# One decoder layer on eight cores: all tokens and memory tokens first, gates and short conv late

## The chip, the cores and the metric

The kernel runs on the eight cores of one Trainium2 chip. Every core runs the same program and computes its own 64 of the 512 output rows; the cores exchange nothing. The time is that of the slowest core in microseconds, measured on the device. The engines of a core are TensorE (PE, its weight loads PEld), VectorE (DVE), ScalarE (ACT), GpSimd (POOL) and SyncE (SP), which here only issues transfers.

## The reference, cut to what matters

One layer works on `x` of 512 tokens by 1024 features and on 256 memory tokens, all in fp32:

```python
xn = rmsnorm(x, g_mix); proj = xn @ w_in
b_a, c_a, h_a, q, k, v, qi, ki, wi, qm, gate_logits = split(proj)
y_a = (b_a * causal_dwconv(c_a * h_a, conv_a_w)) @ w_a_out                  # short conv
y_b = dsa_attention(rmsnorm(q), rmsnorm(k), v, qi, ki, wi) @ w_b_out        # 8 heads, the 128 best keys
km, vm = split(rmsnorm(mem, g_mem) @ w_mem_kv)
y_m = softmax(rmsnorm(qm) @ rmsnorm(km).T * s) @ vm @ w_m_out               # 4 heads, memory
gates = sigmoid(gate_logits)                                                # three per channel
x = x + (gates[0] * y_a + gates[1] * y_b + gates[2] * y_m) @ w_o
up = causal_dwconv(rmsnorm(x, g_ffn) @ w_up, conv_f_w); gate, val = split(up)
return x + (silu(gate) * val) @ w_down
```

The keys of each row come from an indexer: a score of every key over 8 small heads, and then the 128 highest scores are kept, found eight at a time in 16 rounds.

## The kernel before

**Rows.** A core has 68 rows of its own: 64 output rows and 4 rows ahead of them that the two causal convolutions need. Keys, values (`k`, `v`), memory keys and values (`km`, `vm`) and the indexer key are needed for all tokens, so each core computes them whole. Everything else (`q`, `qi`, `qm`, the short conv's `c`, `h`, `b`, the gates `ga`, `gy`, `gm` of the branches short conv, sparse attention and memory, the output weights `wa`, `wy`, `wm` and `wo`, and the feed-forward part `up`, `down`) is computed for the own rows alone.

**Panels.** The weights are read as panels of 1 MB (128 partitions by 2048 fp32) in the order of the list `panels`. SyncE loads them in that order, each into a buffer `raw`; a load that waits for its buffer holds up all that come after it. Before TensorE uses a panel it is split in two: ScalarE copies it to `whi` in the rounded type fp32r (L825, two pieces of 1024 columns), and VectorE or GpSimd writes the rest, `raw - whi`, to `wlo` (L1022 on VectorE, L643 on GpSimd, two pieces). Each product is then three fp32r matmuls (L1156 to L1158: high by high, low by high, high by low). There are four split buffers, so the split of panel p+4 can begin when TensorE has used panel p. The even `up` panels are the exception: `whole()` names them, and TensorE reads them from `raw` as plain fp32.

**Order.** `plan()` writes one list of steps by hand: products, splits, norms, turns (transposes on TensorE), indexer heads `idx`, rounds `topk`, and for each of the ten attention units (8 heads of the sparse attention, 2 pairs of memory heads) the steps `score`, `exp`, `normalise`, `turn p` and `av`. Every engine walks the same list and does its own part of each step in that order. `later(n, ...)` puts a step behind the n-th next product, and `at_unit` says at which panels the units' scores stand. In each engine's queue order is strict: an instruction that waits holds what follows.

Before the change the own rows' panels stand between those of all tokens. Behind `v` 0 come `c`, `v` 1, `h`, `b`, `qm`, `ga`, `wa`, and `km`, `vm` stand among `gy` and `gm`, with the attention units beside them. The merge is `merged = (1+ga)*ya`, then `+ (1+gy)*yb` and `+ (1+gm)*ym` (L912 and L916 on VectorE), half by half. Each half is transposed (turn `mg`), split into `mT_hi` (ScalarE) and `mT_lo` (VectorE, L939), and multiplied by `wo`. `wo`'s result is added to `x2`, and the feed-forward part follows, with 11 pairs of `up` and 12 `down`.

**Who makes `wlo`.** Up to panel `ga` 1 GpSimd makes the second piece of a panel, and both pieces of five panels (`POOL_ALONE`); after that VectorE makes all but the very last.

**Buffers.** There are four `raw` buffers from the start and five more (`FURTHER`), each from one named panel on, when its memory is free.

The functions that the change touches, and what calls them:

## Time and profile before

| | us |
|---|---|
| median of 3 runs | 342.81 (340.88 to 347.63) |
| the profiled execution's own time | 342.01 |
| its span, slowest core (core 1) | 340.2 |
| spans of the eight cores | 336.1 to 340.2 |
| busy: PE, DVE, ACT, POOL | 297.9, 264.5, 201.0, 84.2 |
| mean granted TensorE clock of the cores | 0.963 to 0.972 |
| HBM read | 84.70 MB |

The span is the time from the first to the last instruction of the core; the execution's own time has 1.8 us more around it. A busy share is an average over stages that have different limits, so the stages are read one by one: indexer and top-k from about 55 to 123 us, attention units and gates from 121 to 212 us, `wo` from 223 to 236 us, and then the feed-forward part to the end.

### The profile page before, as it was taken

What the parts mean: (1) busy time and instruction counts of PE and PEld (TensorE: products, weight loads), DVE (VectorE), ACT (ScalarE), POOL (GpSimd) and SP (SyncE); (2) the same over time, 40 slices, a digit from 0 to 9 for tenths busy, and PEclk for the clock granted to TensorE, in tenths of its full rate; (3) what the DMA queues carried; (4) which work ended last, traced back from release to release, by engine and by line L of the source; (5) the groups of instructions that cost most, each with busy time, mean ns of one, the idle gap of its engine ahead of it and who ended that gap; (6) DMA issues with size and microseconds to landing.
All of it is one profiled execution on the core that took longest, in us unless ns stands there. A gap on an engine that the chain in (4) does not pass through costs nothing.

```text
span 340.2 us, 5270 instructions; the slowest of 8 cores (336.1 to 340.2 us)
## 1 busy us (share of the span) xinstructions
PE 297.9 (88%) x1986; PEld 235.4 (69%) x1986; DVE 264.5 (78%) x416; ACT 201.0 (59%) x330; POOL 84.2 (25%) x61
## 2 busy tenths in 40 slices
PE   0599599799999985899999999989999899999954
PEld 0499585597986532366687976546899888888832
DVE  0683484977999999999956657995569888888993
ACT  1777494936547581985757467752555455555741
POOL 2005397581969991011020000000000000000020
PEclk9999969899999998599999999999999999999997
DMA  6977966553379977578696388939999999999601
GB/s 120 308 263 205 311 249 234 190 196 125 118 262 312 313 240 268 218 237 297 235 325 224 144 272 301 353 101 309 326 335 330 339 327 339 348 348 340 236 2 31
DMA packets 15818, 85.31 MB, mean 251 GB/s; under 512 B 1516, under 2 KB 4716, under 8 KB 6576
## 3 DMA queue, kind: packets, MB, share of 16 engines
q1 hardware_dynamic: 15160, 82.78, 72.5%
q0 software_dynamic: 416, 2.10, 1.9%
q8 instruction: 16, 0.26, 0.3%
q10 hardware_dynamic: 216, 0.09, 0.1%
q14 instruction: 10, 0.08, 0.1%
HBM read 84.70 MB, written 0.26 MB: 250 GB/s over the span
## 4 chain that ended last, share of the span: by engine, by line
PE 40%; DVE 34%; ACT 9%; DMA 8%; issue 6%; SPq 2%; POOL 0%; ACTq 0%; DVEq 0%
DVE wlo L1022 17%; PE bank L1156 10%; PE bank L1158 9%; PE bank L1157 9%; DMA x_feat<-x_features 5%; ACT whi L825 5%; DMA row_feat<-row_features 3%; DVE taps L1125 2%; PE bank L1194 2%; PE bank L1377 2%; PE bank L1175 2%; DVE score L1055 2%; PE bank L1398 1%; DVE work L1064 1%; DVE taps L1127 1%
## 5 line engine op out<-in xcount | busy, mean ns | idle before, releaser
L1022 DVE TENSOR_TENSOR wlo<-raw,whi 128x1024 fp32r<-128x1024 f32 (+2 forms) x105 | 129.7, 1272 | 17.2 <-ACT whi L825 16.6
L825 ACT ACTIVATE whi<-raw 128x1024 fp32r<-128x1024 f32 (+2 forms) x128 | 124.5, 1025 | 8.6 <-DMA raw<-panel 6.0
L643 POOL TENSOR_TENSOR wlo<-raw,whi 128x1024 fp32r<-128x1024 f32 (+2 forms) x23 | 59.0, 2587 | 96.7 <-ACT whi L825 96.7
L1194 PE MATMUL bank<-x_t,raw 128*128 128x66 f32 x352 | 54.5, 252 | 1.6 <-DVE wlo L1022 1.0
L1194 PEld LDWEIGHTS bank<-x_t,raw 128*128 128x128 f32 x352 | 51.5, 190 | 2.0 <-issue 1.1
L1156 PE MATMUL bank<-whi,xn_hi 128*128 128x256 f32 x128 | 38.1, 297 | 12.7 <-DVE wlo L1013 12.7
L1156 PE MATMUL bank<-whi,xo_hi 128*68 128x512 f32 (+2 forms) x112 | 42.6, 381 | 1.3 <-POOL wlo L643 1.1
L1158 PE MATMUL bank<-wlo,xo_hi 128*68 128x512 f32 (+2 forms) x112 | 41.7, 373 | 0.0
L1157 PE MATMUL bank<-whi,xo_lo 128*68 128x512 f32 (+2 forms) x112 | 41.6, 372 | 0.0
L1157 PE MATMUL bank<-whi,xn_lo 128*128 128x256 f32 x128 | 37.7, 295 | 0.0
L1158 PE MATMUL bank<-wlo,xn_hi 128*128 128x256 f32 x128 | 37.6, 294 | 0.0
L1156 PEld LDWEIGHTS bank<-whi,xn_hi 128*128 128x128 f32 x128 | 25.9, 202 | 13.2 <-issue 12.6
L1157 PEld LDWEIGHTS bank<-whi,xn_lo 128*128 128x128 f32 x128 | 25.8, 202 | 0.3
L1158 PEld LDWEIGHTS bank<-wlo,xn_hi 128*128 128x128 f32 x128 | 25.8, 202 | 0.0
L1156 PEld LDWEIGHTS bank<-whi,xo_hi 128*68 128x68 f32 (+1 forms) x112 | 16.7, 149 | 12.2 <-POOL wlo L643 2.2
L1208 PE MATMUL bank<-whi,xo_hi 128*66 128x256 f32 x80 | 25.1, 314 | 0.0
L1212 PE MATMUL bank<-whi,xo_lo 128*66 128x256 f32 x80 | 25.0, 312 | 0.0
L650 POOL TENSOR_TENSOR c_stats<-c_stats,m_half 128x8 f32<-128x8 f32 (+3 forms) x8 | 15.2, 1906 | 29.4 <-DVE c_stats L891 29.1
L1213 PE MATMUL bank<-wlo,xo_hi 128*66 128x256 f32 x80 | 22.4, 280 | 0.0
L810 ACT ACTIVATE silu<-conv 128x128 f32<-128x128 f32 x11 | 3.4, 312 | 31.9 <-DVE conv L1131 31.9
L1158 PEld LDWEIGHTS bank<-wlo,xo_hi 128*68 128x68 f32 (+1 forms) x112 | 16.6, 149 | 8.1
L1436 PE MATMUL bank<-whi,hl 128*128 128x512 f32 x44 | 18.6, 423 | 3.6 <-DVE hl L1142 3.6
(202 smaller groups left out, 563.4 us busy)
## 6 DMA issues: line engine op xcount, KB each, us to landing
raw<-panel SPq DMA_DIRECT2D x71, 1024.0 KB, 8.4
raw<-panel SPq DMA_DIRECT2D x4, 512.0 KB, 10.0
x_tok<-x SPq DMA_DIRECT2D x4, 512.0 KB, 9.1
raw<-panel SPq DMA_DIRECT2D x2, 592.0 KB, 9.5
x_feat<-x_features SPq DMA_DIRECT2D x2, 512.0 KB, 10.6
x_feat<-x_features SPq DMA_DIRECT2D x1, 1024.0 KB, 15.8
mem_feat<-mem_features POOLq DMA_DIRECT2D x1, 1024.0 KB, 8.1
mem_tok<-mem POOLq DMA_DIRECT2D x1, 1024.0 KB, 11.8
```

The lines of the kernel that those rows point to most:

```text
L643: pool.tensor_tensor(wlo[at][:, sl], raw[place[p]][:, sl], whi[at][:, sl], ALU.subtract)\
L650: pool.tensor_tensor(st[:, 16:16 + n], st[:, 8:8 + n], m_half[0:rows, 0:n], ALU.pow).then_inc(c_pow, 1)
L825: act.activation(whi[split_at[p] % N_SPLIT][:, sl], raw[place[p]][:, sl], ACT.Copy)\
L1022: dve.tensor_tensor(wlo[at][:, sl], raw[place[p]][:, sl], whi[at][:, sl], ALU.subtract)\
L1156: pe.matmul(o, a[0], b[0], start=start, stop=False)
L1157: pe.matmul(o, a[1], b[0], start=False, stop=False)
L1158: return pe.matmul(o, a[0], b[1], start=False, stop=stop)
L1194: return pe.matmul(ps[:, c * UPR:(c + 1) * UPR], w[:, k, c * P:(c + 1) * P], x2_t[:, k, :], start=start, stop=stop)
L1208: pe.matmul(tb[0:UPR, 0:COLS], x2_hi[:, k, :], w[0][:, k, :], start=k == 0, stop=False)
L1212: pe.matmul(tb[0:UPR, 0:COLS], x2_lo[:, k, :], w[0][:, k, :], start=False, stop=False)
L1213: last = pe.matmul(tb[0:UPR, 0:COLS], x2_hi[:, k, :], w[1][:, k, :], start=False, stop=k == KD - 1)
L1436: pe.matmul(s_bank[half][:, :], hl[:, k, :], w[0][:, c, at], start=k == 0, stop=False)
```

## The change

The list of panels is written anew: first all that all tokens and memory tokens need, then the gates, then the rest.

```diff
 def whole(panel):
-    return panel[0] == "up" and panel[1] % 2 == 0
+    return panel[0] == "up" and panel[1] % 2 == 0 or panel[0] == "ga"
...
-    panels = [("k", 0), ("k", 1), ("qi", 0), ("qi", 1), ("q", 0), ("q", 1), ("v", 0), ("c", 0), ("c", 1), ("v", 1),
-              ("h", 0), ("h", 1), ("b", 0), ("b", 1), ("qm", 0), ("qm", 1)]
-    panels += [("ga", i) for i in range(4)] + [("wa", 0), ("wa", 1), ("km", 0), ("gy", 0), ("gy", 1), ("km", 1)]
-    panels += [("gy", 2), ("gy", 3), ("vm", 0), ("vm", 1), ("gm", 0), ("gm", 1), ("wy", 0), ("gm", 2), ("gm", 3)]
-    panels += [("wm", 0), ("wy", 1), ("wm", 1)] + [("wo", i) for i in range(4)]
+    panels = [(kind, i) for kind in ("k", "qi", "q", "v", "qm", "km", "vm") for i in range(2)]
+    panels += [(kind, i) for kind in ("ga", "gy", "gm") for i in range(4)]
+    panels += [(kind, i) for kind in ("wy", "c", "h", "b", "wm", "wa") for i in range(2)] + [("wo", i) for i in range(4)]
...
-    at_unit = [("ga", 1), ("ga", 2), ("ga", 3), ("wa", 0), ("wa", 1), ("km", 0), ("gy", 0), ("gy", 1), ("gy", 2),
-               ("vm", 0)]
+    at_unit = [("vm", 1)] + [("ga", i) for i in range(4)] + [("gy", i) for i in range(4)] + [("gm", 0)]
...
+                if (kind, i, t) == ("km", 0, 1):
+                    add(("norm", TB + 1), ("norm", TB + 2))
...
-                later(2, ("turn", ("u",)))
-                later(5, ("short conv",))
+                later(1, ("turn", ("u",)))
+                later(2, ("short conv",))
...
-                later(4, ("turn", ("b",)))
-                later(5, ("short conv low",))
+                later(1, ("turn", ("b",)), ("short conv low",))
...
-            if kind == "wm":
+            if kind == "wa":
                 later(1, ("turn", ("mg", i)))
...
-            later(4, ("turn", ("p", u)))
-            later(6, ("av", u))
+            later(3, ("turn", ("p", u)))
+            later(4, ("av", u))
```

The four `ga` panels are no longer split. TensorE reads them from `raw` as plain fp32, against `xo`, the own rows' features as one fp32 tile that VectorE makes with one more instruction. `wlo` is made by VectorE alone, but for the last piece of all. The buffers are no longer given out in a fixed turn: each panel takes the one that is reckoned free first.

```diff
-    FURTHER = {("gy", 3): N_RAW, ("gm", 2): N_RAW + 1, ("wm", 1): N_RAW + 2, ("up", 1): N_RAW + 3,
-               ("up", 4): N_RAW + 4}
+    at = {p: sum(TB if q[0] in ("k", "v") else MB if q[0] in ("km", "vm") else 1 for q in panels[:n])
+          for n, p in enumerate(panels)}
+    place, free_at = [], [0] * N_RAW + [at["vm", 0], at["gy", 3], at["wy", 0], at["c", 0], at["wo", 0]]
+    for n, p in enumerate(panels):
+        place.append(free_at.index(min(free_at)))
+        free_at[place[n]] = at[p] + 1 if whole(p) else at[panels[max(n - 2, 0)]] + (n + 1) / 1000
...
-    POOL_ALONE = [("v", 1), ("h", 0), ("b", 0), ("qm", 0), ("ga", 2)]
-
     def lo_engine(p, piece):
...
-        if (kind, i) in POOL_ALONE:
-            return "pool"
-
-        return "pool" if piece == 1 and p < panel_at["ga", 2] else "dve"
+        return "dve"
...
-                    sp.wait_ge(merged_done, 4)
+                    sp.wait_ge(merged_done, 2)
...
-            for p in range(3, len(panels)):
+            for p in range(3, 6):
+                load_panel(p)
+            sp.wait_ge(feat_lo, KD * 3)
+            sp.dma_start(mem_feat[:, :, :], mem_features).then_inc(mem_feat_landed, 16)
+            for p in range(6, len(panels)):
                 load_panel(p)
...
-                    pool.dma_start(mem_feat[:, :, :], mem_features).then_inc(mem_feat_landed, 16)
...
+                    if g == 4:
+                        dve.tensor_tensor(xo[:, :, :], row_feat[:, :, :],
+                                          cst[:, G0:G0 + KD].unsqueeze(2).to_broadcast([P, KD, R]), ALU.mult)\
+                           .then_inc(xo_done, 1)
...
+            def own_rows_whole(ps, p, part):
+
+                w = whole_panel(p)
+                pe.wait_ge(raw_landed[place[p]], 16 * filled[p])
+                for k in range(4):
+                    last = pe.matmul(ps[0:R, :], xo[:, 4 * part + k, :], w[:, k, :], start=(part, k) == (0, 0),
+                                     stop=(part, k) == (1, 3))
+                return last
...
-                    pe.wait_ge(merged_done, 2 * key[1] + 2)
+                    pe.wait_ge(merged_done, key[1] + 3)
```

The merge begins with `wy` now, goes on with `wm` and ends with `wa`. The short conv's buffers lie in memory that the attention probabilities used, so `c` waits for the last `av`.

Three places show what moved. The first is VectorE between the indexer and the attention units. There MAX and MATCH_REPLACE are one round of top-k, `memn_lo` is the low part of the memory features, and `c_stats` and `qn` belong to the norms of `qm` and `km`. After the change:

```order
L1020 TENSOR_TENSOR wlo<-raw,whi 128x1024 x2
L1061 MAX m<-work 68x8
L1062 MATCH_REPLACE work<-m,work 68x512
L972 SCALAR_TENSOR_TENSOR memn_lo<-mem_feat,cst,memn_hi 128x256 x4
L1020 TENSOR_TENSOR wlo<-raw,whi 128x1024 x2
L883 TENSOR_REDUCE c_stats<-sq 68x4
L885 TENSOR_SCALAR c_stats<-c_stats 68x4
L1061 MAX m<-work 68x8
L1062 MATCH_REPLACE work<-m,work 68x512
L972 SCALAR_TENSOR_TENSOR memn_lo<-mem_feat,cst,memn_hi 128x256 x4
L1020 TENSOR_TENSOR wlo<-raw,whi 128x1024 x2
```

The memory features stood behind the last round of top-k before and now stand among rounds 5 and 6, ahead of the ten last rounds; all of it is ahead of the attention units.

The second place is VectorE from the short conv (`cv`) to `wo`. Before, the merges of `wy` and `wm` stood there:

```order
L912 SCALAR_TENSOR_TENSOR gates<-gates,bank 68x512
L916 TENSOR_TENSOR merged<-merged,gates 68x512
L939 SCALAR_TENSOR_TENSOR mT_lo<-bank,mT_hi 128x272
L1022 TENSOR_TENSOR wlo<-raw,whi 128x1024 x2
L912 SCALAR_TENSOR_TENSOR gates<-gates,bank 68x512
L916 TENSOR_TENSOR merged<-merged,gates 68x512
```

After the change:

```order
L1020 TENSOR_TENSOR wlo<-raw,whi 128x1024 x2
L906 SCALAR_TENSOR_TENSOR gates<-gates,bank 68x512
L910 TENSOR_TENSOR merged<-merged,gates 68x512
L927 TENSOR_TENSOR cv<-cv,bank 128x272
L996 TENSOR_TENSOR ya_lo<-cv,ya_hi 128x272
...
L1020 TENSOR_TENSOR wlo<-raw,whi 128x1024 x2
L906 SCALAR_TENSOR_TENSOR work<-work,bank 68x512
L910 TENSOR_TENSOR merged<-merged,work 68x512
L933 SCALAR_TENSOR_TENSOR mT_lo<-bank,mT_hi 128x272
```

The first half's `mT_lo` stood ahead of the last merge; now it stands behind it.

The third place is TensorE at the same point. Before, a whole product (`ym`, twelve matmuls) stood between the first turn `mg` and `wo` (`mT`):

```order
L1158 MATMUL bank<-wlo,yb_hi 68x512
L1175 MATMUL bank<-ident,merged 128x68 x4
L1156 MATMUL bank<-whi,ym_hi 68x512
L1157 MATMUL bank<-whi,ym_lo 68x512
L1158 MATMUL bank<-wlo,ym_hi 68x512
```

After the change:

```order
L1155 MATMUL bank<-whi,ya_lo 68x512
L1156 MATMUL bank<-wlo,ya_hi 68x512
L1173 MATMUL bank<-ident,merged 128x68 x4
L1154 MATMUL bank<-whi,mT_hi 68x512
L1155 MATMUL bank<-whi,mT_lo 68x512
```

Nothing stands between the turn and `wo` any more.

## Rows read from the trace of the kernel before

**Rows 1.** The page: busy time and share of each engine; the chain that ended last.

```profile
PE 297.9 (88%) x1986; PEld 235.4 (69%) x1986; DVE 264.5 (78%) x416; ACT 201.0 (59%) x330; POOL 84.2 (25%) x61
...
PE 40%; DVE 34%; ACT 9%; DMA 8%; issue 6%; SPq 2%; POOL 0%; ACTq 0%; DVEq 0%
```

**Rows 2.** Windows: stretch, length, busy us (count) of each engine, clock, DMA share, GB/s.

```profile
80.00:130.00 50.00, 48.73 (x263) 33.07 (x263) 46.47 (x68) 31.41 (x42) 41.71 (x17) 1.00 0.71 237
...
148.00:199.00 51.00, 51.00 (x370) 40.09 (x369) 38.44 (x61) 32.21 (x59) 3.53 (x5) 1.00 0.72 246
```

**Rows 3.** Timeline, VectorE and GpSimd: start, duration, line, operation, count, idle before.

```profile
61.20 3.31 DVE L1022 TENSOR_TENSOR wlo<-raw,whi 128x1024 fp32r<-128x1024 f32 x1
71.18 5.70 DVE L1055 SCALAR_TENSOR_TENSOR score<-rl,wi,score 68x512 f32<-68x512 f32 x2 [1.76 <-ACT rl L836]
82.71 0.75 DVE L1055 SCALAR_TENSOR_TENSOR score<-rl,wi,score 68x512 f32<-68x512 f32 x1 [2.01 <-ACT rl L836]
...
120.09 2.76 DVE L1068 SCALAR_TENSOR_TENSOR far<-work,far 68x512 f32<-68x512 f32 x1
...
60.98 2.44 POOL L643 TENSOR_TENSOR wlo<-raw,whi 128x1024 fp32r<-128x1024 f32 x1 [3.88 <-ACT whi L825]
```

**Rows 4.** Timeline, VectorE: a top-k round, the memory features, a norm.

```profile
97.01 0.69 DVE L1063 MAX8 m<-work 68x8 f32<-68x512 f32 x1
...
98.52 0.69 DVE L1063 MAX8 m<-work 68x8 f32<-68x512 f32 x1
...
129.71 0.88 DVE L978 SCALAR_TENSOR_TENSOR memn_lo<-mem_feat,cst,memn_hi 128x256 fp32r<-128x256 f32 x2
...
133.42 0.69 DVE L1035 TENSOR_TENSOR qn<-bank,c_stats 68x512 f32<-68x512 f32 x1 [0.21 <-DVE cv L933]
```

**Rows 5.** Timeline, TensorE: a memory product, and one gate product with its attention unit.

```profile
149.35 0.39 PE L1156 MATMUL bank<-whi,memn_hi 128*128 128x256 f32 x1
...
152.33 0.41 PE L1175 MATMUL bank<-ident,prob 68*128 68x68 f32 x4
...
157.61 0.45 PE L1156 MATMUL bank<-whi,xo_hi 128*68 128x512 f32 x1
...
160.52 0.69 PE L1398 MATMUL bank<-prob_t,v 128*64 128x68 f32 x8
161.14 0.46 PE L1175 MATMUL bank<-ident,prob 68*128 68x68 f32 x4
161.53 1.07 PE L1377 MATMUL bank<-kT,qT 64*68 64x512 f32 x2
162.53 0.45 PE L1156 MATMUL bank<-whi,xo_hi 128*68 128x512 f32 x1
```

**Rows 6.** TensorE after an idle stretch: timeline, and windows (columns as in Rows 2).

```profile
42.90 1.11 PE L1175 MATMUL bank<-ident,qn 128*128 128x128 f32 x4 [4.05 <-DVE qn L1035]
...
42.00:48.00 6.00, 5.10 (x38) 5.10 (x39) 4.29 (x8) 6.00 (x12) 5.02 (x5) 0.50 0.67 236
```

**Rows 7.** Timeline, VectorE: the short conv's first step, and merges between splits.

```profile
127.30 0.42 DVE L992 TENSOR_TENSOR cv<-ubuf,cst 128x272 f32<-128x272 f32 x1
...
217.79 0.68 DVE L912 SCALAR_TENSOR_TENSOR gates<-gates,bank 68x512 f32<-68x512 f32 x1
...
219.11 2.35 DVE L1022 TENSOR_TENSOR wlo<-raw,whi 128x1024 fp32r<-128x1024 f32 x2
...
222.70 0.43 DVE L939 SCALAR_TENSOR_TENSOR mT_lo<-bank,mT_hi 128x272 fp32r<-128x272 f32 x1
```

**Rows 8.** Timeline, TensorE: the start of `wo` and the second turn `mg`.

```profile
223.29 0.42 PE L1156 MATMUL bank<-whi,mT_hi 128*68 128x512 f32 x1 [0.74 <-issue]
...
227.10 0.44 PE L1175 MATMUL bank<-ident,merged 68*128 68x68 f32 x4 [0.87 <-DVE merged L916]
```

**Rows 9.** Waits: who <- for whom: us, times, longest.

```profile
ACT whi L825 <- DMA raw<-panel: 6.0, 6, 3.1
...
SPq L567 <- DVE merged L916: 11.6, 1, 11.6
```

More of the change, by code:

```diff
@@ L139, in plan @@
             for t in range(TB if kind == "v" else MB):
+                if (kind, i, t) == ("km", 0, 1):
+                    add(("norm", TB + 1), ("norm", TB + 2))
                 product("product", (kind, i, t // 2), t % 2)
-                if kind == "v":
-                    both = indexer or rounds
-                    add(both.pop(0))
-                    both = indexer or rounds
-                    add(both.pop(0))
+                for _ in range(2 if (kind, i) == ("v", 0) or kind == "km" else 1):
+                    add(*(indexer or rounds)[:1])
+                    del (indexer or rounds)[:1]
             if kind == "km":
@@ L161, in plan @@
                 add(indexer.pop(0))
-            elif kind != "q" and rounds:
-                add(rounds.pop(0))
+            elif kind == "qm":
+                add(rounds.pop(0), ("features", 5 + 2 * i), ("features", 6 + 2 * i))
             if kind in ("q", "qm") and i == 1:
@@ L258, in hybrid_layer @@
     last_reader = [reader_of[key[0]] for key in uses]
-    place, turn_of_places = [], list(range(N_RAW))
-    for p in panels:
-        place.append(FURTHER[p] if p in FURTHER else turn_of_places.pop(0))
-        turn_of_places.append(place[-1])
     filled = [place[:p + 1].count(place[p]) for p in range(len(panels))]
@@ L377, in hybrid_layer @@
         factors = sb("factors", [P, TB, ID + IH])
-        (x_feat,), (v, vm, kmT), (raw6, raw7) = shared(
+        (x_feat,), (_, mem_feat), (v, vm, kmT), (raw6, raw7) = shared(
             [("x_feat", [P, KD, T], F32)],
+            [("v_space", [P, TB * AW], F32), ("mem_feat", [P, KD, M], F32)],
             [("v", [P, TB, AW], F32), ("vm", [P, MB, AW], F32), ("kmT", [P, 4, M], F32)],
             [("raw6", [P, PANEL], F32), ("raw7", [P, PANEL], F32)])
-        (xn_hi, xn_lo), (memn_hi, memn_lo, mem_feat, mem_tok), (_, gates, raw4), (x2_t, hl, _, raw8, _) = shared(
+        (xn_hi, xn_lo), (memn_hi, memn_lo, _, mem_tok), (_, gates, raw4), (x2_t, hl, _, raw8, _) = shared(
             [("xn_hi", [P, KD, T], F32R), ("xn_lo", [P, KD, T], F32R)],
-            [("memn_hi", [P, KD, M], F32R), ("memn_lo", [P, KD, M], F32R), ("mem_feat", [P, KD, M], F32),
+            [("memn_hi", [P, KD, M], F32R), ("memn_lo", [P, KD, M], F32R), ("gate_space", [P, KD * M], F32),
              ("mem_tok", [P, MB, D], F32)],
@@ L426, in hybrid_layer @@
         first_landed = sem("first_half_panel_landed")
-        raw_landed = [sem(f"raw{i}_landed") for i in range(N_RAW + len(FURTHER))]
+        raw_landed = [sem(f"raw{i}_landed") for i in range(N_RAW + 5)]
         stored = sem("stored")
@@ L470, in whole_panel @@
         def whole_panel(p):
-            return raw[place[p]][:, :].rearrange("p (k n) -> p k n", k=KD)
+            return raw[place[p]][:, :].rearrange("p (k n) -> p k n", k=source[p].shape[1])
         def hi_upto(p, piece):
@@ L707, in after_product @@
                     act.wait_ge(bank_ready, n + 1)
+                    if kind == "c":
+                        act.wait_ge(o_ready, N_UNITS)
                     act.activation((c_tok if kind == "c" else b_tok)[:, :], ps[0:R, :], ACT.Copy, scale=rstd(TB))\
@@ L791, in _ @@
                         act.wait_ge(columns_landed, 16)
+                    if g == 5:
+                        act.wait_ge(bank_ready, use_of["v", 1, 1] + 1)
                     for k in ks:
@@ L911, in after_product @@
                     wait_bank_read(dve, use_of["g" + kind[1], i])
-                    dve.scalar_tensor_tensor(mg if kind == "wa" else gt, gt, 1.0, ps[0:R, :], ALU.add, ALU.mult)\
+                    dve.scalar_tensor_tensor(mg if kind == "wy" else gt, gt, 1.0, ps[0:R, :], ALU.add, ALU.mult)\
                        .then_inc(bank_read["dve"], 1)
-                    if kind != "wa":
+                    if kind != "wy":
                         wait_bank_read(dve, n)
@@ L1256, in do_product @@
                     x = [h[:, 4 * part:4 * part + 4, :] for h in (xo_hi, xo_lo)]
-                    last = own_rows(ps, slice(0, 512), x, p, start=part == 0, stop=part == 1)
+                    if whole(panels[p]):
+                        pe.wait_ge(xo_done, 1)
+                        last = own_rows_whole(ps, p, part)
+                    else:
+                        last = own_rows(ps, slice(0, 512), x, p, start=part == 0, stop=part == 1)
                     bank_done, panel_end = part == 1, True
```

16 lines of the change are left out of this document (5 added, 11 removed).

## The prediction

> **What bounds the kernel now.** I read the page first. TensorE is busy 88% and VectorE 78%, and the chain that ended last is shared by both, 40% and 34% [rows 1]. So neither bounds alone, and I asked in the windows which one does where. From 80 to 130 us VectorE is busy 46.5 of 50 us: it has top-k, and TensorE waits for nothing there only because plain products stand beside it. From 148 to 199 us TensorE is busy all 51 us and VectorE 38.4: attention units and gates are TensorE's [rows 2]. Both engines walk one list, so what counts is how much of each stands beside the other. In the timeline I then read durations.
>
> **GpSimd's pieces, moved to VectorE.** 18 pieces of `wlo` move (GpSimd's 22 ahead of the last, less four of `ga`), and VectorE also loses four `ga` pieces. A piece costs VectorE 1.18 us, two in a row 2.35 [rows 7]. So VectorE gets 14 more, 16 us. But VectorE instructions that run beside a GpSimd piece are often slow now: 3.31 us instead of 1.2, and 5.70 instead of 1.5 for two of `score` (alone 0.75) [rows 3]. Thirteen such instructions between 47 and 124 us, of which the one at 120.09 is the last large one, lose some 17.5 us together. The move is thus free in VectorE's total: -1 us, and the loads are released sooner. `xo`, 544 columns, is about 0.7 us and stands while VectorE waits for the own rows' norm: nothing.
>
> **Stretch 1, from the first round of top-k to the first score.** The last indexer head ends at 83.46 [rows 3] and round 0 of top-k at 84.97, a round being 1.51 (97.01 to 98.52) [rows 4]. Without the slow rows both come about 1.5 us sooner, so VectorE begins at 83.4, and TensorE is at 79.9, at the start of `v` 1. Now the order puts on VectorE, ahead of the units: 15 rounds x 1.51 = 22.6; two steps that apply the threshold 1.4; four splits x 2.35 = 9.4; eight `memn_lo` x 0.44 = 3.5 [rows 4]; three norms, each a `qn` of 0.69 [rows 4] and a reduction of as many columns with its small step, 4.6; two row means 0.3. Sum 41.8. In-order waits come to 2.8 more: 1.6 where the split behind `v` needs ScalarE's copies of the last `v` block, 1.2 where the first `km` norm waits for TensorE. The last `qn` is ready at 83.4 + 44.6 = 128.0. Behind it stand a turn (0.6) and one product (2.9; a memory product is 149.35 to 152.33, less a pause [rows 5]): the units begin at 131.5. TensorE's own work there is 12 products x 2.9, two of `qm` 5.6 and turns 1.6, which would end at 121.7. So it waits about 10 us, 6 of them at `km` 0, whose last four of eight feature steps need `memn_lo`, behind round 6.
>
> **Stretch 2, units and gates.** TensorE leads. A unit beside a gate product is 4.92 us (157.61 to 162.53): product 2.91, `av` 0.62, turn 0.39, score 1.00 [rows 5]. VectorE has about 4.4 per step, so it follows. A `ga` panel was 2.8 and is now four plain fp32 matmuls of 512 columns. No row shows one with 128 rows. From below: 0.70, as three fp32r matmuls. From above: 1.06, a score with 64 rows and 512 columns [rows 5]. I take 0.95, nearest to the score, 3.8 a panel: +4.0 for four, between 0 and +5.8. To the end of `wy` 0: 4 x 3.8 + 9 x 2.9 + 8 scores 8.0 + 2 memory scores 1.4 + 10 turns 3.9 + 9 `av` 5.8 = 60.4. That is 191.9.
>
> **Stretch 3, from `wy` to `wo`.** VectorE ends its last split of stretch 2 at 192.7. Until the first half's `mT_lo` it has eleven splits x 2.35 = 25.9; merges 2 x 0.68 + 4 x 1.32 (217.79 to 219.11 [rows 7]) = 6.6; `c` by `h` 0.75; the short conv 2.4 (127.30 to 129.71 [rows 7, 4]); four small steps of 0.43 (`ym_lo`, `b`, `ya_lo`, `mT_lo`) 1.7. Sum 37.4, and in-order waits for ScalarE's halves 3.3: `mT_lo` is there at 233.4. TensorE's own work is 0.8 + 11 x 2.83 + 0.7 = 32.6, that is 224.5. It can be ahead by the three split panels, so it waits late, about 2.6 us for `ya_lo` ahead of `wa` 0 and 6.5 ahead of `wo`. Now `mT_lo` stands behind the last merge and nothing covers the turn [rows 8]. `wo` begins at 233.4; it began at 223.29: +10.1. The wait of the second turn, 0.87 [rows 8], goes, since both halves are merged by then.
>
> **The clock after the wait.** After a wait of 4.05 us TensorE had a granted clock of 0.50 (1.2 GHz) from 42 to 48 us [rows 6], about 5.4 us at half speed, 2.7 lost. `wo` is TensorE's own path, and it now follows a wait of 6.5 us: +2.7, at least 0.
>
> **Transfers and the feed-forward part.** SyncE's wait of 11.6 us for the merge [rows 9] goes mostly, since the ninth buffer is free behind `wm`. That shortens nothing: ScalarE waits for panels 6.0 us in all [rows 9], all before 126 us; later panels are in time. The memory features now come early, in a slack stretch, and that takes some of the 6.0. The whole `ga` panels keep their buffers until used, so SyncE stands still from about 108 to 136 us, and `gy` 1 lands near 143, two products ahead of its split's use. The feed-forward part is unchanged in order: 0, and up to +0.5 because the last `down` panel waits for a buffer that is freed one panel later.
>
> **Sum.** 10.1 - 0.9 + 2.7 = +11.9 us on the profiled execution's 342.01, which is 0.8 below the median of the three runs. I predict 354.
>
> **Rivals.**
> *VectorE keeps up (faster, 0.14).* If VectorE's share of stretches 1 and 3 is short enough, TensorE bounds throughout: 121.7 + 60.4 + 32.6 + a hand-over of 1.9 = 216.6, -6.7, less 0.87, so 334.5. The point from which it decides is VectorE's 44.6 us in stretch 1 falling under 38 and its 41 in stretch 3 under 34. For it: many slow rows vanish. Against it: I took every duration from rows without GpSimd, and a round of top-k is 1.51 beside GpSimd and alone.
> *Only stretch 1 costs (same, 0.27).* If the split panels in store cover VectorE's lateness in stretch 3, `wo` begins at 191.9 + 32.6 + 1.9 = 226.4: +3.1 - 0.9, so 344.2. For it: before, VectorE's merges came 3 us late in the same way and `wo` waited 0.74 [rows 8]. Against it: the product that covered the turn is gone.
> *The clock stays low (slower still, 0.09).* If TensorE, with pauses in stretch 1, stays at 1.2 GHz for three more products there, `vm` begins about 5 us later: 359. For it: one pause of 4 us brought 6 us of it [rows 6]. Against it: the work behind the pause is dense. By the Trainium skill, TensorE: Matmul & The Clock Gate, What's actually happening, the low clock is the default and activity releases it; by that rule every pause starts this rival, while the trace shows the low clock only behind some pauses, as at 42 us.
> *The change isn't what it says:* the order of instructions shows that it is; no chance.
>
> **How the numbers follow.** The forecast has 0.50. A verdict needs about 2% here, so 336 to 350 is no change. Faster 0.14, same 0.27, slower 0.50 + 0.09 = 0.59. The range leaves out the first rival and little else: from 340, under the second, to 361, the third with a `ga` matmul at its upper bound (+1.8). The forecast's own range is 350 to 358: -4.0 for a cheap `ga` matmul, +1.8 for a dear one, -2.7 without the low clock.
>
> **What would show it.** In the new profile TensorE waits for `memn_lo` at the first `km` product, about 6 us; the first score is near 131; four plain matmuls of a gate take 3.8 us; TensorE waits 5 us or more for VectorE ahead of `wo`, with the clock at 0.50 behind it; `wo` begins near 234; and from there to the end it takes what it took. If the first score comes before 124, stretch 1 was wrong; if `wo` follows `wa` within 3 us, stretch 3 was. GpSimd is idle in both cases, and no `wlo` row is over 1.3 us.

## The result and the profile after

The changed kernel took 353.5 us (median of 4 runs, 351.0 to 354.1), and the kernel before, on the same chip and in the same rounds, 342.9. The ratio is 1.026, with a 95% interval of 1.023 to 1.030: slower. The forecast was 354, from 340 to 361. In some executions of any of these kernels the cores of one die show a lower granted clock and take some per cent longer; the ratios leave them out, and of the profiles only that of a_pool_back is of such an execution, a mild one.

The page after, engines and chain, answers to [rows 1]:

```profile
PE 303.8 (86%) x1970; PEld 237.1 (67%) x1970; DVE 263.3 (75%) x431; ACT 192.8 (55%) x322; POOL 28.6 (8%) x38
...
PE 42%; DVE 33%; DMA 11%; ACT 6%; issue 5%; SPq 2%; ACTq 0%; DVEq 0%
```

VectorE's sum is 1.2 us lower although it has taken over GpSimd's pieces. TensorE's is 5.9 higher, and its span 11.4. Where the rest of the span went is seen in the idle times of TensorE's timeline (core 0, the slowest; start, duration, operation, and in brackets the idle time before it with its releaser):

```profile
98.24 0.36 PE L1154 MATMUL bank<-whi,memn_hi 128*128 128x256 f32 x1 [0.78 <-DVE memn_lo L972]
...
104.39 0.55 PE L1154 MATMUL bank<-whi,memn_hi 128*128 128x256 f32 x1 [4.43 <-DVE memn_lo L972]
...
121.99 0.63 PE L1173 MATMUL bank<-ident,qn 128*128 128x128 f32 x4 [1.55 <-DVE qn L1033]
...
132.13 1.07 PE L1388 MATMUL bank<-kT,qT 64*68 64x512 f32 x2
133.13 3.65 PE L1194 MATMUL bank<-raw,xo 128*68 128x512 f32 x8
...
220.26 0.67 PE L1154 MATMUL bank<-whi,ya_hi 128*68 128x512 f32 x1 [2.71 <-issue]
...
228.08 0.44 PE L1173 MATMUL bank<-ident,merged 68*128 68x68 f32 x4 [0.77 <-DVE merged L910]
232.04 0.66 PE L1154 MATMUL bank<-whi,mT_hi 128*68 128x512 f32 x1 [3.52 <-issue]
```

The first `km` product waits twice for `memn_lo`, 5.2 us together; 132.13 is the first attention score; a `ga` panel is the eight records that follow it (four matmuls, each recorded as two); and the last row is the first product of `wo`, which stood at 223.29 in [rows 8]. The windows (stretch, length, busy us of each engine, granted clock, DMA share, GB/s) answer to [rows 2] and show the clock:

```profile
80.00:130.00 50.00, 42.81 (x313) 39.71 (x312) 41.81 (x78) 20.96 (x38) 5.66 (x9) 0.93 0.35 127
...
104.40:110.40 6.00, 6.00 (x28) 6.00 (x29) 5.90 (x11) 0.00 (x0) 0.00 (x0) 0.50 0.42 154
...
148.00:199.00 51.00, 51.00 (x278) 29.93 (x277) 42.04 (x58) 37.51 (x60) 0.00 (x0) 1.00 0.89 314
220.00:224.00 4.00, 3.74 (x11) 2.17 (x12) 3.46 (x5) 3.48 (x4) 0.00 (x0) 0.61 1.01 344
232.00:237.00 5.00, 4.96 (x12) 2.76 (x13) 2.36 (x2) 0.00 (x0) 0.00 (x0) 0.52 0.97 347
248.00:256.00 8.00, 7.11 (x49) 7.00 (x49) 3.91 (x9) 3.27 (x6) 0.55 (x1) 0.79 0.55 190
```

From 80 to 130 us TensorE was busy 48.7 us before and is busy 42.8 now. The level of 1.2 GHz, a granted clock of 0.50, appears behind the 4.43 us wait, and nearly all through 232 to 237. VectorE's timeline has the ends on which the forecast rested:

```profile
83.42 0.67 DVE L1062 MATCH_REPLACE8 work<-m,score 68x512 f32<-68x512 f32 x1
...
97.61 1.68 DVE L972 SCALAR_TENSOR_TENSOR memn_lo<-mem_feat,cst,memn_hi 128x256 fp32r<-128x256 f32 x4
...
103.76 1.67 DVE L972 SCALAR_TENSOR_TENSOR memn_lo<-mem_feat,cst,memn_hi 128x256 fp32r<-128x256 f32 x4
...
112.92 0.69 DVE L883 TENSOR_REDUCE c_stats<-sq 128x4 f32<-128x512 f32 x1 [2.07 <-ACT sq L673]
...
127.90 0.69 DVE L1033 TENSOR_TENSOR qn<-bank,c_stats 128x512 f32<-128x512 f32 x1 [0.21 <-DVE far L1066]
...
231.45 0.43 DVE L933 SCALAR_TENSOR_TENSOR mT_lo<-bank,mT_hi 128x272 fp32r<-128x272 f32 x1
```

Four points are on every core: the first `MAX8` of top-k, the first score, the first product of `wo`, and the first `up` product. Cut there, the profiled (slowest) core of each kernel gives:

| us | start of top-k | to first score | to `wo` | to first `up` | to the end | span |
|---|---|---|---|---|---|---|
| before, core 1 | 83.5 | 37.9 | 101.9 | 12.7 | 104.2 | 340.2 |
| after, core 0 | 82.6 | 49.5 | 99.9 | 13.8 | 105.8 | 351.6 |
| difference | -0.9 | +11.7 | -2.0 | +1.1 | +1.6 | +11.4 |

Of the five parts, "to first score" and "to `wo`" are the same on all eight cores of a kernel within 2 us. The start of top-k is not: 80.5 to 83.5 before, 77.0 to 82.6 after. So the experiments are read by the parts, and by the ratio of the timed runs.

**An account in TensorE's terms.** From the start of top-k to `wo` the kernel before took 139.8 us. TensorE's waits of 0.4 us or more there sum to 7.5. From 134 to 146 us its granted clock was 0.58; it was busy for 9.7 of these 12 us, so the low clock lost 4.1 (where TensorE waits, it costs nothing more). After, it is 149.4: waits 14.2, low clock 3.0 (104.4 to 110.4) and 1.5 (220 to 224, 3.7 us busy at 0.61), and 4 x (3.58 - 2.79) = 3.2 for the plain fp32 panels. What is left is 128.2 before and 127.5 after. So this list gives waits +6.7, plain fp32 +3.2 and low clock +0.4, together 10.3 for a difference of 9.6: it closes within a microsecond. It says where TensorE's time went, not yet what set it.

### The profile page after: what moved, and what is told of

It is laid out like the page before. It is cut to its first block, busy times and chain, and to the rows that moved or that the text cites. A ratio compares the mean times of both kernels' runs of the same rounds, so it can differ in the third digit from the quotient of the medians.

```text
span 351.6 us, 5221 instructions; the slowest of 8 cores (344.1 to 351.6 us)
## 1 busy us (share of the span) xinstructions
PE 303.8 (86%) x1970; PEld 237.1 (67%) x1970; DVE 263.3 (75%) x431; ACT 192.8 (55%) x322; POOL 28.6 (8%) x38
## 4 chain that ended last, share of the span: by engine, by line
PE 42%; DVE 33%; DMA 11%; ACT 6%; issue 5%; SPq 2%; ACTq 0%; DVEq 0%
DVE wlo L1020 17%; PE bank L1154 9%; PE bank L1155 9%; PE bank L1156 9%; DMA raw<-panel 7%; DMA x_feat<-x_features 5%; PE bank L1194 4%; ACT whi L819 3%; DVE taps L1123 3%; PE bank L1388 2%; PE bank L1201 2%; DVE work L1062 2%; PE bank L1173 2%; DVE m L1061 2%; PE bank L1409 1%
## 5 line engine op out<-in xcount | busy, mean ns | idle before, releaser
L1020 DVE TENSOR_TENSOR wlo<-raw,whi 128x1024 fp32r<-128x1024 f32 (+2 forms) x119 | 136.8, 1191 | 22.0 <-ACT whi L819 21.7
L819 ACT ACTIVATE whi<-raw 128x1024 fp32r<-128x1024 f32 (+2 forms) x120 | 116.4, 1022 | 8.9 <-DMA raw<-panel 5.2
L1154 PE MATMUL bank<-whi,xo_hi 128*68 128x512 f32 (+2 forms) x96 | 37.2, 388 | 0.0
L1155 PE MATMUL bank<-whi,xo_lo 128*68 128x512 f32 (+2 forms) x96 | 36.1, 377 | 0.0
L1156 PE MATMUL bank<-wlo,xo_hi 128*68 128x512 f32 (+2 forms) x96 | 36.1, 376 | 0.0
L1154 PE MATMUL bank<-whi,memn_hi 128*128 128x256 f32 x64 | 19.8, 309 | 5.2 <-DVE memn_lo L972 5.2
L1154 PEld LDWEIGHTS bank<-whi,xo_hi 128*68 128x68 f32 (+1 forms) x96 | 15.1, 157 | 9.0 <-issue 3.2
L1156 PEld LDWEIGHTS bank<-wlo,xo_hi 128*68 128x68 f32 (+1 forms) x96 | 14.9, 155 | 6.7
L638 POOL TENSOR_TENSOR c_stats<-c_stats,m_half 128x8 f32<-128x8 f32 (+3 forms) x8 | 16.2, 2029 | 37.4 <-DVE c_stats L885 37.4
## 6 DMA issues: line engine op xcount, KB each, us to landing
x_feat<-x_features SPq DMA_DIRECT2D x2, 512.0 KB, 10.3
```

Source lines behind the costliest of these rows:

```text
L638: pool.tensor_tensor(st[:, 16:16 + n], st[:, 8:8 + n], m_half[0:rows, 0:n], ALU.pow).then_inc(c_pow, 1)
L819: act.activation(whi[split_at[p] % N_SPLIT][:, sl], raw[place[p]][:, sl], ACT.Copy)\
L1020: dve.tensor_tensor(wlo[at][:, sl], raw[place[p]][:, sl], whi[at][:, sl], ALU.subtract)\
L1154: pe.matmul(o, a[0], b[0], start=start, stop=False)
L1155: pe.matmul(o, a[1], b[0], start=False, stop=False)
L1156: return pe.matmul(o, a[0], b[1], start=False, stop=stop)
```

## The experiments

Ratios are to the kernel before on the same chip, with 95% intervals. The table gives the medians over the cores of the same parts; the expectations and rows follow.

| kernel | ratio | start of top-k | to first score | to `wo` |
|---|---|---|---|---|
| before | 1 | 81.6 | 37.9 | 101.6 |
| after | 1.026 [1.023, 1.030] | 79.5 | 50.4 | 99.9 |
| b_all_dve | 1.008 [1.004, 1.012] | 79.8 | 43.6 | 102.7 |
| b_pool_late | 0.998 [0.995, 1.002] | 82.1 | 37.9 | 102.0 |
| b_ga_whole | 0.981 [0.974, 0.989] | 81.8 | 38.7 | 93.8 |
| a_pool_back | 1.029 [1.022, 1.037] | 81.6 | 50.5 | 99.9 |
| a_split_ga | 1.029 [1.020, 1.037] | 82.1 | 54.1 | 97.2 |
| a_turn_covered | 1.015 [1.006, 1.024] | 80.9 | 50.0 | 96.4 |
| a_chb_back | 1.025 [1.018, 1.033] | 80.0 | 71.2 (core 0) | 79.2 (core 0) |
| a_rounds_less | 1.026 [1.020, 1.033] | 79.4 | 50.5 | 99.9 |
| a_lo_first | 1.027 [1.024, 1.031] | 81.3 | 49.5 | 99.9 |
| a_lo_first_less | 1.025 [1.020, 1.030] | 80.6 | 50.4 | 99.9 |
| a_both_fixes | 1.019 [1.013, 1.024] | 81.6 | 49.5 | 96.4 |
| a_rotation | none | 80.8 | 50.4 | 99.9 |

### GpSimd's pieces: b_all_dve, a_pool_back, b_pool_late

The first is the kernel before with one function changed:

```diff
-        if (kind, i) in POOL_ALONE:
-            return "pool"
-
-        return "pool" if piece == 1 and p < panel_at["ga", 2] else "dve"
+        return "dve"
```

> The kernel before, with all of GpSimd's split pieces on VectorE and nothing else changed (22 pieces move). Theory A (the move is free in VectorE's total, because the slow rows beside GpSimd go): 22 pieces x 1.18 = 26 us more against 17.5 us of slow rows less, so VectorE's busy sum rises by 8.5 us, all of it before 130 us, where TensorE partly covers it; topk round 0 starts 1 to 2 us sooner, first score within 3 us of before, time 341 to 347 us (ratio 1.00 to 1.012). Rival (GpSimd's help was what let VectorE keep up in the top-k stretch): first score 8 us or more later, time 350 or more, and this alone would be the change's loss. Third (contention was dearer than I read): faster, 336 or less.

It is 0.8% slower, inside theory A. The first score comes 5.7 us later behind the start of top-k, and since that is 1.8 sooner, 3.9 us later in all, where theory A had at most 3. VectorE's busy sum is 6.4 us higher (270.9), where 8.5 was expected. TensorE's timeline there (core 0) has waits that the kernel before hadn't, and then the old ones:

```profile
111.51 0.44 PE L1172 MATMUL bank<-ident,c_tok 68*128 68x68 f32 x4 [2.69 <-DVE c_tok L901]
...
138.34 0.69 PE L1172 MATMUL bank<-ident,qn 68*128 68x68 f32 x4 [4.05 <-DVE qn L1032]
```

The account holds here within 1 us too: waits 13.6, and 10.9 us busy at a clock of 0.70 (133 to 150 us) lose 3.3; 146.0 less these is 129.1. So the move isn't free by itself. The pieces came into the stretch in which VectorE has no idle time.

The second gives the pieces back in the changed kernel:

```diff
+        if (kind, i) in (("v", 1), ("qm", 0)):
+            return "pool"
+        return "pool" if piece == 1 and p < panel_at["ga", 0] else "dve"
-        return "dve"
```

> The changed kernel, with GpSimd taking the second piece of every panel from qi to vm and both of v 1 and qm 0, 14 pieces, as the kernel before did. Theory A (no gain from GpSimd, since its pieces slow VectorE's rows beside them): VectorE's busy sum falls by less than 6 us, slow wlo and score rows of 2 to 5 us come back, and the time stays at 350 to 356 (ratio to before 1.022 to 1.038). Rival (the missing help of GpSimd is the loss): VectorE's chain from the first round of top-k to the first score, 44.5 us of work, is shorter by 8 us or more, first score near 123, time 345 or less.

Theory A held. The timelines of VectorE, GpSimd and TensorE (core 0) show why 14 pieces less on VectorE leave its sum at 265.0 instead of 263.3:

```profile
94.79 4.43 DVE L974 SCALAR_TENSOR_TENSOR memn_lo<-mem_feat,cst,memn_hi 128x256 fp32r<-128x256 f32 x4
...
96.53 2.41 POOL L633 TENSOR_TENSOR wlo<-raw,whi 128x1024 fp32r<-128x1024 f32 x1 [0.88 <-ACT whi L821]
...
102.57 3.73 DVE L974 SCALAR_TENSOR_TENSOR memn_lo<-mem_feat,cst,memn_hi 128x256 fp32r<-128x256 f32 x4
...
105.26 0.55 PE L1156 MATMUL bank<-whi,memn_hi 128*128 128x256 f32 x1 [5.36 <-DVE memn_lo L974]
```

Four `memn_lo` steps take 4.43 and 3.73 us where they took 1.68 and 1.67 (4.44 and 3.73 on cores 4 and 5), and TensorE's wait for them grows from 4.43 to 5.36. Beside what GpSimd runs counts more than how much it takes over: before, much of its time fell beside `MAX8` and `MATCH_REPLACE8`, which kept their 0.69 and 0.67. By the Trainium skill, SBUF — State Buffer, Who interferes with whom, a VectorE instruction with two inputs in SBUF contends with a GpSimd instruction that reads SBUF, over ports that only one of the two can hold, and one with at most one such input does not. The rows of `memn_lo` (two tensor inputs, 4.43 for 1.68) and those of `MAX8` (one input, 0.69 in both) agree.

The third moves only the five pieces ahead of top-k to VectorE, in the kernel before (`panel_at["v", 0] < p` added to the condition):

> The kernel before, with only the five second pieces of qi, q and v 0 moved from GpSimd to VectorE, where VectorE has idle time; GpSimd keeps its other pieces. Theory A (beside GpSimd some of VectorE's rows take 2 to 4 times as long; ahead of top-k that delays it, in top-k GpSimd's help outweighs it): top-k begins 1 to 2.5 us sooner as with all pieces moved, and the part to the first score stays at 37.9 us: 1 to 2 us faster, ratio 0.994 to 0.998. Rival (top-k's start is set by TensorE or by transfers): no difference, 1.000 within 0.003.

The rival held: 0.998, and top-k begins no sooner (82.1 against 81.6, with 3 to 7 us between the cores of one kernel). VectorE waits for others ahead of top-k, so its slow rows there cost nothing. A forecast that subtracts them gains too much.

### Plain fp32 gates: a_split_ga and b_ga_whole

```diff
-    return panel[0] == "up" and panel[1] % 2 == 0 or panel[0] == "ga"
+    return panel[0] == "up" and panel[1] % 2 == 0
```

> The changed kernel with the four ga panels split in three fp32r products again, instead of plain fp32. TensorE gets 4 x (3.58 - 2.79) = 3.2 us less, VectorE 8 pieces x 1.18 = 9.4 us more, ScalarE 8 whi more, in the units' stretch, where TensorE leads and VectorE has 9 us of slack in 51. Theory A (wo begins when VectorE's work behind the units is done, and VectorE is late there): nothing gained or some loss, wo at 232 to 236, time 352 to 358. Rival (plain fp32 on TensorE is part of the loss): 3 us faster than the changed kernel, 349 to 351.

Nothing is gained, as theory A has it, but at another place than I said. To `wo` it is 2.7 us shorter, and to the first score 3.7 longer: splits are made three panels ahead, so those of `ga` come ahead of the units, and the last `qn` is later (TensorE, core 0):

```profile
124.83 1.09 PE L1173 MATMUL bank<-ident,qn 128*128 128x128 f32 x4 [4.46 <-DVE qn L1033]
```

The reverse edit, in the kernel before (the same line, `xo`, and the function `own_rows_whole` of the change; nothing else):

> The kernel before, with only the four ga panels as plain fp32 products (four pieces less on VectorE, four less on GpSimd, xo 0.7 us more on VectorE, TensorE 4 x 0.8 = 3.2 us more). Here ga stands from 119 to 143 us where VectorE is busy 19.4 of 20 us and TensorE waits 5 us for it. Theory A (plain fp32 costs where TensorE bounds and gains where VectorE does): VectorE's 4.7 us less outweigh the 3.2 us, 0 to 3 us faster, ratio 0.991 to 1.000. Rival (TensorE's time counts everywhere): 2 to 4 us slower, ratio 1.006 to 1.012. A third: four more buffers held until the product make later panels land late, slower by more.

This is the fastest of all, 0.981, and more than the 0 to 3 us of theory A. Windows of the kernel before (core 1), then of this one (core 0):

```profile
120.00:134.00 14.00, 9.50 (x38) 4.28 (x35) 13.40 (x17) 8.23 (x12) 8.72 (x4) 1.00 0.76 272
134.00:146.00 12.00, 9.72 (x24) 4.13 (x25) 11.86 (x22) 9.02 (x17) 0.56 (x1) 0.58 0.54 187
```

```profile
80.00:130.00 50.00, 50.00 (x239) 30.10 (x237) 41.72 (x73) 23.62 (x35) 27.18 (x13) 1.00 0.64 221
...
133.00:150.00 17.00, 16.47 (x100) 11.20 (x99) 16.75 (x29) 14.39 (x25) 1.11 (x2) 1.00 0.99 350
```

Before, VectorE is full and TensorE waits, and then runs 12 us at 0.58. Now TensorE is busy all 50 us to 130, at full clock. Its waits over the whole way are 2.4 instead of 7.5, the low clock's 4.1 is gone, and 3.2 are paid: -6.0, measured -7.0 (132.8 against 139.8). Theory A had not counted that with the wait the low clock behind it goes.

### Where TensorE waits at the end of the stretch: a_turn_covered

```diff
-    panels += [(kind, i) for kind in ("wy", "c", "h", "b", "wm", "wa") for i in range(2)] + [("wo", i) for i in range(4)]
+    panels += [("wy", 0)] + [(kind, i) for kind in ("c", "h", "b") for i in range(2)]
+    panels += [("wm", 0), ("wy", 1), ("wa", 0), ("wm", 1), ("wa", 1)] + [("wo", i) for i in range(4)]
```

(With it the waits on `merged_done` count to 2 and 4 for the turns, and to 3 for the ninth buffer.)

> The changed kernel with the output-weight panels in another order: wy 0, c, h, b, wm 0, wy 1, wa 0, wm 1, wa 1, so that the first half of merged is done two products ahead of wo and its turn is covered. Same work. Theory A (stretch 3's loss is the wait ahead of wo, 4.3 us with its turn, and the low clock behind it, 2.3 us): the wait of 3.52 us ahead of wo falls under 1 us, the granted clock in the first 5 us of wo is 1.00, and the time is 4 to 7 us less than the changed kernel's: 346 to 350. Rival (VectorE's total is the bound up to the feed-forward part and the wait only moves): TensorE waits as long in wo or at the first up panel instead, gain under 2 us, 352 to 354.

The wait ahead of `wo` falls from 3.52 to 0.74 and its clock is 1.00 on all cores; TensorE, core 0:

```profile
219.91 0.42 PE L1155 MATMUL bank<-whi,ya_hi 128*68 128x512 f32 x1 [2.69 <-issue]
...
230.97 0.41 PE L1155 MATMUL bank<-whi,mT_hi 128*68 128x512 f32 x1 [0.74 <-issue]
```

The way to `wo` is 3.5 us shorter and that to the first `up` 0.8. The ratio falls by 0.011, some 3.9 us, just under the 4 to 7 expected. The intervals of the two ratios still touch (to 1.024 here, from 1.023 for the changed kernel), but the part to `wo` is 96.4 us on all eight cores against 99.9. So stretch 3's wait is a real part of the loss, and a matter of the order of the output weights.

### Where it waits at the start: a_chb_back, a_rounds_less, a_lo_first, a_lo_first_less, a_both_fixes

`c`, `h`, `b` and the short conv go back between `v` 0 and `qm` (their panels, delays and places in memory as before):

```diff
+    panels += [("v", 0), ("c", 0), ("c", 1), ("v", 1), ("h", 0), ("h", 1), ("b", 0), ("b", 1)]
```

> The changed kernel with the six panels c, h and b (and the short conv) back in the top-k stretch, between v 0 and qm, as the kernel before had them; units, gates, GpSimd, plain fp32 ga and buffers as in the changed kernel. From the first round of top-k to wo the changed kernel takes 49.5 to 50.4 and then 99.9 us on every core. Theory A (the order of the work is the loss: TensorE has no work to stand beside top-k, and VectorE is late behind the units): first part 60 to 67 us, with VectorE's chain of some 64 us and 17.8 us of TensorE's own rows beside it; second part 77 to 80 us with no wait over 1 us ahead of wo; sum 5 to 8 us less, time 346 to 349 on this chip scale of 345 before (ratio 1.002 to 1.012). Rival (the order is neutral, and GpSimd's pieces or the buffers are the loss): ratio 1.02 or more.

Theory A fell here: 1.025, no gain. That is the ratio of the rival, but not for its reasons: GpSimd's pieces gained nothing (a_pool_back), and the buffers nothing in the trace (a_rotation). The way from top-k to `wo` is 150.5 us (71.2 + 79.2), as in the changed kernel (50.4 + 99.9). The six panels brought TensorE work, but VectorE as many splits, and the memory products still stand behind both; TensorE and a window, core 0:

```profile
115.40 0.55 PE L1156 MATMUL bank<-whi,memn_hi 128*128 128x256 f32 x1 [5.88 <-DVE memn_lo L974]
...
121.55 0.55 PE L1156 MATMUL bank<-whi,memn_hi 128*128 128x256 f32 x1 [3.26 <-DVE memn_lo L974]
...
115.00:128.00 13.00, 9.35 (x48) 9.11 (x48) 12.69 (x25) 1.33 (x4) 1.22 (x2) 0.56 0.60 212
```

The wait for `memn_lo` is 9.1 us instead of 5.2, and 13 us at 0.56 follow or lie between. Which own-rows work stands beside top-k isn't the point; that the memory's steps stand behind top-k in VectorE's queue may be.

Next, rounds were left out:

```diff
-    rounds = [("topk", r) for r in range(TOPK // 8)]
+    rounds = [("topk", r) for r in range(TOPK // 8) if not 4 <= r < 8]
```

> The changed kernel with 12 rounds of top-k instead of 16; rounds 4 to 7 are left out (48 entries are kept instead of 64 of that part, so the output differs). 4 x 1.51 = 6.0 us less on VectorE alone, ahead of the first score. Theory A (VectorE's chain sets the first score): the part from the first round to the first score falls from 49.5 by 5 to 6.0 us, and the time by the same: ratio to before 1.008 to 1.013. Rival 1 (TensorE's wait for memn_lo and the low clock behind it set it, and VectorE follows): the part falls by under 3 us. Rival 2 (stretch 3 alone decides, VectorE being late there whatever the start): the first score moves and wo does not, time unchanged.

No gain at all. The edit didn't do what I meant: the list is taken from in order, so the places that fall empty are the last four, beside `km`, and not those ahead of `memn_lo`. TensorE and VectorE, core 0:

```profile
99.17 0.55 PE L1154 MATMUL bank<-whi,memn_hi 128*128 128x256 f32 x1 [4.43 <-DVE memn_lo L972]
...
128.96 0.68 DVE L1082 SCALAR_TENSOR_TENSOR prob<-far,bank 68x512 f32<-68x512 f32 x1 [10.80 <-PE bank L1388]
```

The 4.43 is unchanged to the digit, and VectorE now idles 10.8 us ahead of the first score. It still tells something. On every core the last `qn` now ends 40.8 us behind the start of top-k and not 46.0, and yet the first score comes at 48.9 to 51.5. Behind the norms, TensorE alone needs about as long as VectorE's last rounds do: 6.0 us of VectorE's work there can go and win 0.6 us at best.

```diff
-                add(rounds.pop(0), ("features", 5 + 2 * i), ("features", 6 + 2 * i))
+                add(*(("features", g) for g in range(5, 9)) if i == 0 else ())
+                add(rounds.pop(0))
```

> The changed kernel with the four steps of memory features placed right behind the first qm product, ahead of the next round of top-k and the next split, instead of two behind each qm product. Same work. The first score comes 49.5 to 50.4 us behind the start of top-k now, with a wait of 4.43 us for memn_lo inside it and a low clock behind that. Leaving out four rounds (6.0 us of VectorE) did not move it, so VectorE's sum alone does not set it. Theory B (both engines arrive together: TensorE by its wait of 4.43 us and the low clock behind it, VectorE by its sum): the wait falls under 1 us, VectorE's chain with some 3.9 us of idle time in it becomes the bound, the first score comes 2 to 4 us sooner: ratio to before 1.014 to 1.022. Theory C (TensorE's wait and clock alone set it): 6 to 9 us sooner, ratio 1.002 to 1.010. Theory A (VectorE's sum alone): 0 to 1 us.

> The same as the kernel above it and with rounds 4 to 7 of top-k left out (the output differs), so that both TensorE's wait for memn_lo and 6.0 us of VectorE are gone. Theory B (both arrive together): first score 7 to 10 us sooner than in the changed kernel, 40.5 to 43 us behind the start of top-k, 4 to 6 us sooner than without the rounds' removal; ratio to before 0.998 to 1.008. Theory C (TensorE alone): no more than with the features first alone, within 1 us of it.

The waits for `memn_lo` are gone, and nothing is gained: 49.5 us on core 0, as in the changed kernel. TensorE (core 0) gets as far as the turn of `qm` and waits there, for VectorE's `qn`:

```profile
115.09 0.69 PE L1174 MATMUL bank<-ident,qn 68*128 68x68 f32 x4 [5.74 <-DVE qn L1034]
...
98.00:109.00 11.00, 11.00 (x95) 11.00 (x95) 10.79 (x20) 6.85 (x11) 1.22 (x2) 1.00 0.47 177
109.00:121.00 12.00, 6.22 (x32) 5.79 (x30) 9.52 (x22) 2.16 (x5) 2.31 (x4) 0.72 0.48 179
```

The window behind the old place of the wait now has the full clock, and the next one has the wait and the low clock. Theories B and C both fall with this, since each gave at least 2 us; theory A's 0 to 1 is what came. ScalarE's squares for `km` 0 and VectorE's last `qn`, core 0 of a_lo_first:

```profile
112.59 0.84 ACT L674 ACTIVATE sq<-bank,n_stats 128x256 f32<-128x256 f32 x2 [7.74 <-issue]
...
128.44 0.69 DVE L1034 TENSOR_TENSOR qn<-bank,c_stats 128x512 f32<-128x512 f32 x1 [0.21 <-DVE far L1067]
```

Top-k starts at 83.15 us here and at 82.61 in the changed kernel, so these stand 29.4 and 45.3 us behind it in both, though TensorE has its product `km` 0 ready some 2.8 us sooner. On all eight cores of both kernels the last `qn` ends 46.0 us behind the start of top-k. So VectorE's queue sets this time, and TensorE waits for it at one place or another. The `qn` of `qm` stands in that queue behind the reduction for `km` 0, which waits for the norm of the memory rows, so TensorE's wait moved there. With the last four places of rounds empty as well, the second kernel is the same within its interval (1.025), which refutes the 7 to 10 us of theory B. What remains untested is the other side: rounds taken from ahead of that norm, or the norm of the memory rows made sooner.

> The changed kernel with the memory features behind the first qm product and the output weights in the order wm 0, wy 1, wa 0, wm 1, wa 1. The second alone took 3.5 us off the way from the first score to wo and 0.8 behind it. If VectorE is a store of late work that one stretch hands to the next (rival), the gain of the first is swallowed in the second, and the time is that of the second alone, ratio 1.013 to 1.018. If the two stretches are apart, since TensorE leads in the units between them (theory B), the gains add: 6 to 8 us off the changed kernel, ratio 1.003 to 1.010.

1.019, near a_turn_covered's 1.015 with intervals that overlap: the one edit that gains does, the other adds nothing. Since the first edit had no gain of its own, this kernel doesn't tell whether gains of the two stretches add.

### Buffers: a_rotation

```diff
-        place.append(free_at.index(min(free_at)))
-        free_at[place[n]] = at[p] + 1 if whole(p) else at[panels[max(n - 2, 0)]] + (n + 1) / 1000
+        place.append(FURTHER[p] if p in FURTHER else free_at.pop(0))
+        free_at.append(place[n])
```

> The changed kernel with its buffers for panels taken in rotation, as before, instead of by release (the five further buffers come in with gy 0, c 0, wm 0, wm 1 and up 1). Same order, same work. My forecast gave buffers by release nothing: every panel lands before its split. Theory (transfers are not on the path here): first score and wo at the same distance from the start of top-k (50 and 150 us) within 0.5 us, time within 2 us of the changed kernel's, ratio 1.020 to 1.032. Rival (buffers by release hide landings that would be late): splits of gy, c or wo wait for their panels, 3 us or more slower, ratio 1.035 or more.

Only one of its timed runs can be compared, so it has no ratio. In its profile the two parts are 50.4 and 99.9 us, those of the changed kernel. So in the trace buffers by release are worth nothing here; by the clock it stays open.

## Why the prediction was right, and where it wasn't

**VectorE's start and sum** held: 84.1 for the end of the first round (83.4 predicted), and -1.2 us in the sum (-1). No `wlo` row is over 1.23 us. But I took the move of pieces as free because the sum was equal. By b_all_dve it costs 0.8% alone, some 2.9 us: a slow row where VectorE idles is no saving (b_pool_late), and a piece in the top-k stretch is a cost. In the sum this was not lost, since I costed stretch 1 by all of VectorE's work in it.

**Stretch 1.** The last `qn` begins at 127.9 and ends at 128.6 (ready at 128.0 predicted), the first score is at 132.1 (131.5), and the wait at `km` 0 is 5.2 us (6). VectorE is at work all the way, but for 1.44, 2.07 and 0.21 us, so its sum was the right way to the time. The steps that missed are beside it. I had TensorE wait 10 us and gave the low clock to a rival with 0.09. The waits are 7.2, and the low clock of that rival came, 3.0 us from 104.4 to 110.4. The chain that ended last runs through it (start, duration, work):

```profile
103.76 0.49 DVE memn_lo L972
104.39 0.55 PE bank L1154
...
112.05 0.85 ACT sq L673 x2
112.92 0.70 DVE c_stats L883
113.72 0.69 DVE qn L1033
```

But it isn't what sets the time. ScalarE's squares at 112.05 wait for two things: for TensorE's product, whose last matmul ends at 111.6 in spite of the low clock, and for the norm of the memory rows, which goes from VectorE over GpSimd and ends at 111.96 (core 0):

```profile
110.64 0.21 DVE L960 TENSOR_SCALAR n_stats<-n_stats 128x1 f32<-128x1 f32 x2
...
110.87 1.09 POOL L617 TENSOR_TENSOR n_stats<-n_stats,m_half 128x1 f32<-128x1 f32 x2 [7.13 <-DVE n_stats L960]
...
112.05 0.84 ACT L673 ACTIVATE sq<-bank,n_stats 128x256 f32<-128x256 f32 x2 [7.74 <-PE bank L1156]
```

The profile names TensorE there, but in a_lo_first, where TensorE is ready 2.8 us sooner, the squares come at the same distance from the start of top-k. I had counted 1.2 us in which VectorE waits for TensorE; it is 2.07, and it waits for its own row means by way of GpSimd and ScalarE. That is also why the rival's +5 us did not follow: here the low clock filled time in which TensorE would else have waited. Low clock later on does reach the first score: six cores have a second stretch of it, some 38 to 45 us behind the start of top-k, and theirs comes at 50.2 to 51.5 us; on the two cores without, it is 49.5.

**Stretch 2.** A `ga` panel is 3.58 us, four matmuls of 0.895 (0.95 predicted, from bounds of 0.70 and 1.06), 0.9 less in all. A panel of twelve fp32r matmuls takes 2.79, 0.2325 each, so a plain fp32 matmul takes 3.85 times as long; by the Trainium skill, FP8 and Floating Point Precision, TensorE Precision Notes, true fp32 takes four passes, which agrees. `wy` 0 ends near 191.1 (191.9).

**Stretch 3.** `mT_lo` is ready at 231.9 (233.4), the wait for `ya_lo` is 2.71 (2.6), `wo` begins at 232.0 (233.4 to 234). Between the last `wa` product and `wo` 4.7 us pass (6.5 predicted). What I left out is the low clock behind the wait for `ya_lo`: 0.61 from 220 to 224, 1.5 us. The rival "only stretch 1 costs" fell, and by a_turn_covered the wait was worth some 3.9 us.

**The clock after the wait and the rest.** I put +2.7 for `wo`'s low clock and -0.87 for the second turn. On the slowest core it is +1.1 up to the first `up` product and +1.6 behind it: the right size, and a wrong place for half of it. On the other cores `wo` has its low clock too (0.50 to 0.71), but on six of eight the rest takes 103.0 to 104.2 us against 104.2 before. Cores 0 and 5 have a second stretch of low clock, 248 to 256 us on core 0, at 0.79, and 105.7 to 105.8 us. Why only these two is open; the waits ahead are the same 0.59 us on a core with and one without it. So the total came so near partly by luck. `wo` began 8.8 us later than before and not 10.1, nothing shows the -0.87 by itself, and the +1.6 at the end is a matter of which core is slowest: by the medians over the cores the five parts differ by -2.1, +12.5, -1.7, +1.1 and -0.4 us.

**Transfers.** As forecast they bound nothing, though landing is tighter than "two products ahead". The waits after answer to [rows 9]:

```profile
SPq L552 <- PE bank L1194: 40.0, 4, 28.3
...
ACT whi L819 <- DMA raw<-panel: 5.2, 5, 3.0
```

SyncE's merge wait is gone, it stands still 28.3 us at a stretch for the `ga` panels (108 to 136 forecast), and ScalarE waits 5.2 us (6.0 before).

**The cause, then.** In TensorE's terms the loss is in its waits for VectorE, +6.7 us from top-k to `wo`, and in the plain fp32 gates, +3.2, though by a_split_ga nothing is gained when these are split again. That VectorE's queue sets both waits is shown: for the end by a_turn_covered, and for the start by the last `qn`, which ends 46.0 us behind the start of top-k on all cores of the changed kernel and of a_lo_first, wherever TensorE waits. That a lighter VectorE ahead of the norm of `qm` would shorten the start is only argued from that, and a_rounds_less shows that TensorE's own work then soon bounds.

## What to carry to other kernels

Ask of a piece of work not how much it costs an engine but where: the same four plain fp32 panels gained 1.9% where VectorE was full and TensorE waited, and nothing in the changed kernel, where they cost TensorE 2.7 us beside the units and spared VectorE 3.7 ahead of them. A wait that is removed by a new order often comes back at the next result of the late engine, at the same size; look for the next one in the queue before counting the gain. An account of one engine's waits, its busy time at low clock and its changed instructions should close within a microsecond or so before a cause is named. And it names places only: a low clock or a wait on an engine costs nothing if another engine sets the next step anyway, so compare distances from one fixed event, such as the start of top-k, in kernels with and without it.
